# Last gate projections moved into the attention drain, three loads and the x1 reads asked for at other times, and another order of the last tile's normalization

## What was changed

- Of the sixteen fourth-group gate projections, twelve are spread over the 40 steps of head 7, and the last four stand in the first four of the eight passes that held value products alone.
- Parts 1 to 3 of the second gate weights are asked for after the 14th, 15th and 16th normalized tile, not only after the x tiles they waited for.
- The second weights of the odd input projection (w1c[1]) are asked for when tile 15 of layer 0's output projection has its first quarter, not after its last and the tile's additions.
- x1 of tile n+1 is asked for ahead of the store of tile n, not behind it.
- In the last tile the product of PSUM and the post-norm weights no longer waits for the reciprocal deviation. Three quarters are then finished by VectorE, each by one multiply-add into the residual, and one by ScalarE (scale) and GpSimd (add).

```diff
@@ -69,7 +70,7 @@
     out = []
     for h in range(8):
         us = head_units(h + 1) if h < 7 else [("g3", cc, tg, 3) for cc in range(4) for tg in (3, 2, 1, 0)]
-        n, done = len(us), 0
+        n, done = len(us) - (G3_DRAIN if h == 7 else 0), 0
         for hs in range(STEPS_A_HEAD):
             tgt = cum[hs + 1] * n // cum[-1]
             if h == 0:
@@ -77,7 +78,7 @@
             out.append(us[done:max(done, tgt)])
             done = max(done, tgt)
         assert done == n
-    return out + [[] for _ in range(LV)]
+    return out + [[u] for u in us[n:]] + [[] for _ in range(LV - G3_DRAIN)]
 
 
 def g0_bank(cc, tg):
...
@@ -939,6 +943,27 @@
             A.wait_ge(yb_done, 32)
             for n in range(16):
                 s4, rs = 32 + 4 * (n % 4), 64 + 2 * (n % 4)
+                if n == 15:
+                    for dg in range(4):
+                        b, f, d = FL["o1", n, dg]
+                        if dg == 3:
+                            A.wait_ge(psum_done, 16)
+                            A.activation(out=stat[:, rs:rs + 1], in_=stat[:, rs:rs + 1], func=AF.Identity, scale=1.0 / D,
+                                         bias=epsc[:, 0:1]).then_inc(pbias_done, 1)
+                        A.wait_ge(full[b], f)
+                        if dg >= 2:
+                            A.wait_ge(psq_done, 4 * n + dg - 1)
+                        A.activation(out=sqe[dg % 2][:], in_=banks[b], func=AF.Square,
+                                     accum_out=stat[:, s4 + dg:s4 + dg + 1]).then_inc(psq_done, 1)
+                    A.wait_ge(psq_done, 64)
+                    A.wait_ge(pbias_done, 1)
+                    A.activation(out=stat[:, rs + 1:rs + 2], in_=stat[:, s4 + 3:s4 + 4], func=AF.Sqrt, scale=1.0 / D,
+                                 bias=stat[:, rs:rs + 1]).then_inc(pstd_done, 1)
+                    A.wait_ge(ptmp_done, 1)
+                    A.wait_ge(prcp_done, 16)
+                    A.activation(out=tmp1[0][:], in_=tmp1[0][:], func=AF.Copy,
+                                 scale=stat[:, rs + 1:rs + 2]).then_inc(pscl_done, 1)
+                    continue
                 for dg in range(4):
                     b, f, d = FL["o1", n, dg]
                     A.wait_ge(full[b], f)
...
@@ -1251,25 +1278,33 @@
                 V.wait_ge(prcp_done, n + 1)
                 if n == 0:
                     V.wait_ge(gp1_in, 16)
-                if n < 15:
-                    for dg in range(4):
-                        b, f, d = FL["o1", n, dg]
-                        if dg >= 2:
-                            V.wait_ge(padd_done, 4 * n + dg - 1)
-                        V.scalar_tensor_tensor(out=tmp1[dg % 2][:], in0=banks[b], scalar=stat[:, rs:rs + 1],
-                                               in1=gp1[:, dg * 512:(dg + 1) * 512], op0=MUL,
-                                               op1=MUL).then_inc(drained[b], 1)
-                    continue
-                V.wait_ge(xr1_io[n % 3], 32 * (n // 3) + 16)
                 for dg in range(4):
                     b, f, d = FL["o1", n, dg]
-                    sl = slice(dg * 512, (dg + 1) * 512)
-                    V.scalar_tensor_tensor(out=tmp1[dg][:], in0=banks[b], scalar=stat[:, rs:rs + 1], in1=gp1[:, sl],
-                                           op0=MUL, op1=MUL).then_inc(ptmp_done, 1)
                     if dg >= 2:
-                        V.wait_ge(ptmp_done, dg + 1)
-                        V.tensor_tensor(out=xr1[n % 3][:, sl], in0=xr1[n % 3][:, sl], in1=tmp1[dg][:],
-                                        op=ADD).then_inc(pfin_done, 1)
+                        V.wait_ge(padd_done, 4 * n + dg - 1)
+                    V.scalar_tensor_tensor(out=tmp1[dg % 2][:], in0=banks[b], scalar=stat[:, rs:rs + 1],
+                                           in1=gp1[:, dg * 512:(dg + 1) * 512], op0=MUL,
+                                           op1=MUL).then_inc(drained[b], 1)
+
+            for dg in range(4):
+                b, f, d = FL["o1", 15, dg]
+                if dg == 3:
+                    V.tensor_reduce(out=stat[:, rs:rs + 1], in_=stat[:, s4:s4 + 3], axis=mybir.AxisListType.X,
+                                    op=ADD).then_inc(psum_done, 1)
+                V.wait_ge(psq_done, 61 + dg)
+                if dg < 2:
+                    V.wait_ge(padd_done, 59 + dg)
+                V.tensor_tensor(out=tmp1[dg][:], in0=banks[b], in1=gp1[:, dg * 512:(dg + 1) * 512],
+                                op=MUL).then_inc(ptmp_done, 1)
+            V.wait_ge(pstd_done, 16)
+            V.reciprocal(out=stat[:, rs + 1:rs + 2], in_=stat[:, rs + 1:rs + 2]).then_inc(prcp_done, 1)
+            V.wait_ge(prcp_done, 16)
+            V.wait_ge(xr1_io[15 % 3], 32 * (15 // 3) + 16)
+            V.wait_ge(ptmp_done, 4)
+            for dg in (1, 2, 3):
+                sl = slice(dg * 512, (dg + 1) * 512)
+                V.scalar_tensor_tensor(out=xr1[15 % 3][:, sl], in0=tmp1[dg][:], scalar=stat[:, rs + 1:rs + 2],
+                                       in1=xr1[15 % 3][:, sl], op0=MUL, op1=ADD).then_inc(pfin_done, 1)
 
 
         def gpsimd_program():
...
@@ -1290,6 +1325,8 @@
                 G.wait_ge(x_in_s[n % 7], 32)
                 if p == 0:
                     behind_fill(("gpre", 3))
+                else:
+                    G.wait_ge(xn_done, 13 + p)
                 load(wg[1][:, 4 * p:4 * p + 4, :], w0g[1][:, 4 * p:4 * p + 4, :], wg1_in[p])
             behind_fill(("g", 0, 3, 0))
             load(wg[0][:], w0g[2], wg2_in)
@@ -1374,6 +1411,9 @@
             load(w1ct[0][:], w1c[0], w1c_in[0])
             for n in range(16):
                 G.wait_ge(xr0_io[n % 2], 32 * (n // 2) + 16)
+                if n == 15:
+                    behind_fill(("o0", 15, 0))
+                    load(w1ct[1][:], w1c[1], w1c_in[1])
                 for dg in range(4):
                     b, f, d = FL["o0", n, dg]
                     sl = slice(dg * 512, (dg + 1) * 512)
...
@@ -1393,8 +1433,6 @@
                     G.wait_ge(acq_done, gg)
                 G.tensor_tensor(out=acq[:], in0=acq[:], in1=sqs[gg % 2][:], op=ADD).then_inc(acq_done, 1)
 
-            behind_fill(("o0", 15, 3))
-            load(w1ct[1][:], w1c[1], w1c_in[1])
             G.wait_ge(xr0_io[0], 256)
             G.wait_ge(xr0_io[1], 256)
             G.wait_ge(xn1_done, 16)
@@ -1459,13 +1497,13 @@
 
             for n in range(16):
                 G.wait_ge(xr1_io[n % 3], 32 * (n // 3) + 16)
-                for dg in range(4 if n < 15 else 2):
+                for dg in range(4 if n < 15 else 1):
                     b, f, d = FL["o1", n, dg]
                     sl = slice(dg * 512, (dg + 1) * 512)
                     if n < 15:
                         G.wait_ge(drained[b], d)
                     else:
-                        G.wait_ge(ptmp_done, dg + 1)
+                        G.wait_ge(pscl_done, 1)
                     G.tensor_tensor(out=xr1[n % 3][:, sl], in0=xr1[n % 3][:, sl], in1=tmp1[dg % 2][:],
                                     op=ADD).then_inc(padd_done, 1)
 
...
@@ -1594,22 +1632,26 @@
             b, f, d = FL["s", 7, 0, 3]
             Q.wait_ge(full[b], f)
             load(gp1[:], gb_d[3], gp1_in)
-            for n in range(16):
-                if n == 1:
-                    Q.wait_ge(yb_done, 32)
+            def xr1_load(n):
                 if n >= 3:
                     Q.wait_ge(xr1_io[n % 3], 32 * (n // 3))
                 load(xr1[n % 3][:], x1_d[(15 - n) * 128:(16 - n) * 128, :], xr1_io[n % 3])
+
+            xr1_load(0)
+            Q.wait_ge(yb_done, 32)
+            for n in range(16):
+                if n + 1 < 16:
+                    xr1_load(n + 1)
                 if n < 15:
                     Q.wait_ge(padd_done, 4 * n + 4)
                     Q.dma_start(out=out_d[(15 - n) * 128:(16 - n) * 128, :], in_=xr1[n % 3][:]).then_inc(xr1_io[n % 3], 16)
                     continue
-                for dg in range(4):
+                for dg in (1, 2, 0, 3):
                     sl = slice(dg * 512, (dg + 1) * 512)
-                    if dg < 2:
-                        Q.wait_ge(padd_done, 60 + dg + 1)
+                    if dg == 0:
+                        Q.wait_ge(padd_done, 61)
                     else:
-                        Q.wait_ge(pfin_done, dg - 1)
+                        Q.wait_ge(pfin_done, dg)
                     Q.dma_start(out=out_d[0:128, sl], in_=xr1[n % 3][:, sl]).then_inc(out_q[dg], 16)
             Q.wait_ge(xr1_io[0], 32 * 5 + 16)
             Q.wait_ge(xr1_io[1], 32 * 5)
```

## The computation

```python
for layer in (0, 1):
    h = rms_norm(x, ln_pre[layer])              # over D = 2048
    o = even_mixer(h) if layer == 0 else odd_mixer(h)
    x = x + rms_norm(o, ln_post[layer])         # the tail of each layer

def even_mixer(h):                              # layer 0
    q, k, v, u, g = split(h @ w_in)             # 8 heads of 128, 1024 pooled channels, 2048 gates
    a = stick_breaking_attention(q, k, v)       # sigmoid(-q.k), reverse cumulative product, @ v
    po = multiscale_pool(u, pool_w, pool_scale)
    return (concat([a, po]) * silu(g)) @ w_out

def odd_mixer(h):                               # layer 1
    hc, bc, cc, ga, gb, g = split(h @ w_in)
    c_out = bc * conv3(cc * hc)
    d = silu(layer_norm(conv31(ga * sigmoid(gb)) + b))
    return (concat([c_out, d]) * silu(g)) @ w_out
```

## The kernel as it stood

| what | value |
|---|---|
| time, median of 3 runs | 2137.07 us (2133.58 to 2174.5) |
| the profiled execution's own time | 2134.28 us |
| its span on the slowest core | 2133.2 us (others from 2126.2 us) |
| TensorE (PE) busy | 2094.2 us, 98% |
| VectorE, ScalarE, GpSimd busy | 987.9, 637.9, 605.8 us |
| granted TensorE clock, core 1 | 0.998 of full |
| last output stores, 256 KB each | 2.1 us to landing |

### Its profile

One profiled execution on the slowest core, in us unless ns is written; L12 is line 12 of the kernel. 1 busy time (PEld: TensorE's weight loads), 2 busy tenths in 40 slices (PEclk: granted clock), 3 DMA queues, 4 the chain that ended last, 5 costly groups with the idle time before them and its releaser, 6 DMA issues.

```text
span 2133.2 us, 33406 instructions; the slowest of 8 cores (2126.2 to 2133.2 us)
## 1 busy us (share of the span) xinstructions
PE 2094.2 (98%) x11472; PEld 1041.5 (49%) x11472; DVE 987.9 (46%) x1179; ACT 637.9 (30%) x1301; POOL 605.8 (28%) x651
## 2 busy tenths in 40 slices
PE   7899999999999999999999999999999999999998
PEld 4844455555555444444445555544444444444443
DVE  4500177787777687444444343557222332322222
ACT  4511255555554311233332221443000000012221
POOL 0000166666666401133323343400000000003333
PEclk9999999999999999999999999999999999999999
DMA  9841166666677518777674434574322223364434
GB/s 243 200 65 30 23 100 100 102 105 102 97 107 111 81 36 131 173 190 182 192 178 114 110 88 100 123 193 148 70 40 40 40 40 55 69 114 158 151 144 159
DMA packets 237269, 240.30 MB, mean 113 GB/s; under 512 B 185393, under 2 KB 212529, under 8 KB 221361
## 3 DMA queue, kind: packets, MB, share of 16 engines
q1 hardware_dynamic: 213970, 166.34, 29.6%
q0 software_dynamic: 23136, 71.83, 21.3%
HBM read 215.58 MB, written 50.33 MB: 125 GB/s over the span
## 4 chain that ended last, share of the span: by engine, by line
PE 92%; DMA 4%; ACT 1%; DVE 1%; issue 1%; POOL 1%; SPq 0%; ACTq 0%; DVEq 0%; POOLq 0%
PE ps L451 62%; PE ps L727 10%; PE ps L648 10%; PE ps L581 3%; PE ps L551 2%; PE ps L668 2%; DMA ATt<-At 1%; PE ps L498 1%; PE ps L608 1%; DMA xt<-x 1%; PE ps L560 1%; DMA wg<-w0g 1%; DMA xq<-x 0%; DMA R<-xe 0%; ACT sqd L745 0%
## 5 line engine op out<-in xcount | busy, mean ns | idle before, releaser
L451 PE MATMUL ps<-R,w1s 128*128 128x512 bf16 x2048 | 442.2, 379 | 0.0
L451 PE MATMUL ps<-R,wh 128*128 128x512 bf16 x1536 | 376.8, 379 | 0.0
L1320 POOL TENSOR_TENSOR At<-Cr 128x512 bf16<-128x512 f32 (+3 forms) x320 | 288.7, 912 | 265.0 <-DVE Cr L1019 237.6
L451 PEld LDWEIGHTS ps<-R,w1s 128*128 128x128 bf16 x2048 | 200.4, 98 | 241.6
L451 PE MATMUL ps<-R,wg 128*128 128x512 bf16 x1344 | 295.9, 381 | 1.0 <-DVE R L984 1.0
L451 PE MATMUL ps<-R,w1c 128*128 128x512 bf16 x1024 | 224.3, 379 | 1.5 <-DMA R<-xn 1.5
L1019 DVE TENSOR_TENSOR_SCAN Cr<-ps,Cr,msk 128x512 f32<-128x512 f32 (+2 forms) x192 | 208.0, 1083 | 29.0 <-ACT ps L809 10.8
L451 PEld LDWEIGHTS ps<-R,wh 128*128 128x128 bf16 x1536 | 146.0, 98 | 136.6
L809 ACT ACTIVATE ps<-ps 128x512 f32<-128x512 f32 (+3 forms) x320 | 164.9, 520 | 149.9 <-PE ps L551 149.3
L451 PEld LDWEIGHTS ps<-R,wg 128*128 128x128 bf16 x1344 | 131.0, 98 | 156.8 <-issue 3.8
L1019 DVE TENSOR_TENSOR_SCAN Cr<-ps,msk 128x512 f32<-128x512 f32 (+3 forms) x128 | 143.2, 1119 | 101.7 <-ACT ps L809 82.8
(11 more groups left out here) (135 smaller groups left out, 1881.4 us busy)
## 6 DMA issues: line engine op xcount, KB each, us to landing
xr<-x SPq DMA_DIRECT2D x16, 1024.0 KB, 8.0
x1s<-xr SPq DMA_DIRECT2D x16, 1024.0 KB, 4.9
w1s<-w1s POOLq DMA_DIRECT2D x8, 2048.0 KB, 15.3
xr<-x1s SPq DMA_DIRECT2D x16, 1024.0 KB, 6.8
out<-xr SPq DMA_DIRECT2D x15, 1024.0 KB, 4.7
wh<-w0h POOLq DMA_DIRECT2D x32, 384.0 KB, 5.5
xt<-x SPq DMA_DIRECT2D x8, 1024.0 KB, 12.9
xq<-x SPq DMA_DIRECT2D x8, 1024.0 KB, 14.2
```

The lines of the kernel that those rows point to most:

```text
L451: ins = T.matmul(banks[b], lhsT=w[:, dc, c0:c0 + 128], rhs=src[:, dc, tg * 512:(tg + 1) * 512], start=(dc == 0), stop=(dc == 15))
L1320: G.tensor_tensor(out=At[t % 5][:, 0:n], in0=C[:, 512 * c:512 * c + n], in1=C[:, 512 * c + 1:512 * c + 1 + n], op=SUB).then_inc(sub_done, 1)
```

## Measured

Slower: a run takes 0.75% more time than it did.

The changed kernel took 2153.05 us (median of 4 runs, from 2150.34), the kernel before 2136.04 us (median of 4). The ratio is 1.0075, 95% interval 1.0061 to 1.0088: slower by 16 us, where 7 us less had been forecast. Ratios and their intervals here leave out the runs in which the cores of one die ran at a clearly lower granted clock and took longer; medians of runs do not.

A forecast was written before the change was run, and what follows sets the result against it. TensorE, busy for 98% of the span, was taken to bound the kernel. Savings of 1.5 + 3.5 + 1.5 + 3.3 less a 2.5 cost gave 7.3 us, from about 2135 to 2128 us, range 2121 to 2135 us.

The forecast's parts named there:

- the start: Kernel start: TensorE waits 2.3 us for a transposed tile; asking for three second-gate weight parts later should return about 1.5 us.
- The drain of the attention: End of the attention: four projections between value products remove a 2.1 us transpose wait and 1.4 us clock loss, 3.5 us.
- the half-rate stretch: Right behind the attention's last transpose waits: granted clock 0.52 for 3 us, costing about 1.4 us, expected to go.
- new waits in head 7: Head 7, losing four of sixteen projections as cover for its steps: a cost of 2.5 us.
- The layer-1 load: First layer-1 projection: its 1.5 us wait for a transpose goes because its load lands earlier, saving 1.5 us.
- The tail: After the last matmul: a shorter chain with three multiply-adds of 0.69 us, ending near 2127.8, 3.3 us saved.
- The x1 reads: Reads of x1 asked for ahead of stores: the prediction's sum has no term for them.
- The rival I had named: Head 7 bound by its sigmoid, scan and difference chain: over 10 us cost, time 2140 us; no separate chance given.

## Looking back

### Why the prediction was wrong

**The main cause.** Three parts of the second gate weights, 512 KB each, were asked for at 80.0 to 85.1 us instead of 64 to 68 us, and so among the four DMA transposes of the last x tiles (issued from 75.9 to 95.2 us). The transposes slowed from 5.2 to 10.0 us each to as much as 31.1 us, and TensorE, which needs the transposed tiles for the first gate group, waited 23.0 us for them where it had waited 2.3 us (on the slowest core of each kernel). Behind these waits it ran at a granted clock of 0.50 to 0.84 for a while, 3.5 us more by an estimate from these clocks. The first attention scores came 17.0 us later (median of the cores), and the kernel 0.75% slower (16 us). With the deferral alone taken out of the changed kernel it took 2135.02 us, ratio 0.9985 (0.9972 to 0.9998) to the kernel before; the deferral alone, put into the kernel before, made 2155.65 us (ratio 1.0102, 1.0053 to 1.0151). With the same loads in the changed kernel asked for only after the last transpose had landed, every transpose took 3.6 to 5.5 us and the kernel 2130.56 us (ratio 0.9967, 0.9951 to 0.9982). So it was neither the loads being late nor the transposes themselves, but the two being under way together.

**The step that failed: the start.** I had read the 2.3 us wait for a transposed tile as the price of sharing the DMA engines with these loads, and put 1.5 us as what asking later returns. That sharing costs was right: with the loads wholly behind the transposes TensorE waited for none of them, and the first scores came 4.9 us earlier than with the loads at their old time. But I did not follow the loads to their new time. The old requests at 61 to 68 us had ended at 84.5 us, ahead of three of the four transposes: 3703 transpose packets went through in 5 us once the loads had ended, 876 in the 5 us before. The new waits, on the 14th, 15th and 16th normalized tile, are the same events that release the transposes of three of these tiles. That is in the program, and the two packet counts were in the trace of the kernel before. The sum had 1.5 us saved here, and the runs showed 17.0 us lost. The Trainium skill ("DMA: Bandwidth & Descriptors", Rules for kernel authors) says that transfers issued by different engines run on the same 16 DMA engines and interleave. The trace agrees: packets of both queues share these 5 us windows, and a transpose packet is under way for 297 ns in the worst of them against 23 ns with no such load.

**The drain of the attention: half right.** I had expected the wait for the last transposes (2.1 us) and the half-rate stretch behind it (1.4 us) to go, 3.5 us, against 2.5 us of new waits in head 7. The waits for those transposes did go. But in head 7 TensorE then waited 3.2 us for scans, 1.6 us for a gated product and 0.9 us for evictions, 5.7 us where it had waited 2.2 us for evictions: 3.5 us of new waits, not 2.5. That the scan waits come from the longer bare runs of steps between whole projections fits the trace; the runs do not separate it from other reasons. From the first scores to pooling the time grew by 1.9 us (median of the cores), and the low clock that I had counted in full appears on only three of eight cores before. With the deferral taken out, moving the four projections back from the drain to head 7 made that stretch 1.7 us shorter. Attention and pooling together grew by 1.5 us in the mean of the cores (828.8 to 830.3 us), where I had put 1.0 us saved.

**The layer-1 load: right in kind.** I had put 1.5 us on moving the second layer-1 weights ahead. The wait for the last transpose of layer 0's output went, on all eight cores; the stretch shortened by 1.0 us. I had taken the 1.5 us of the slowest core, but the median of the cores had waited 0.85 us. It is the same overlap with the other sign: before, this load was asked for at 1093.5 us and landed in 12.6 us, and the transpose issued at 1099.1 us took 8.8 us. After, the load had landed (asked for at 1108.2 us, 9.3 us) when the transpose was issued at 1119.3 us, which took 3.8 us.

**The tail: right in kind, too large.** I had put 3.3 us and it saved 2.1 us (9.4 to 7.3 us from the last matmul to the end). I took 0.69 us for each of the three multiply-adds. They took 3.08 us together instead of 2.07: 752, 747 and 1753 ns. The slow one started while GpSimd's own addition (2144.7 to 2146.5 us) was running; the second had started just ahead of it and was not slowed. The kernel before had the like in its chain: an addition of the same size that started beside one of GpSimd took 1.75 us, and I had read only the later one with nothing beside it, 0.69 us:

```profile
2127.88 1.75 DVE xr L1271
```

No run had the GpSimd addition taken away, so this cause is read from the trace and not shown.

**The x1 reads** gave nothing that the trace shows, as I had assumed by leaving them out of the sum: the last stretch, from the first of the last projections on, shortened by 2.1 us, which is what the tail saved.

**The rival I had named** (head 7 bound by its chain, over 10 us) was not what happened: the waits there are 5.7 us in all.

### What to carry to other kernels

Before a load is moved, list what will be under way on the DMA engines at its new time, transposes above all, and read from the trace how a transpose does beside a load and without one. A load that is not urgent belongs wholly ahead of a run of DMA transposes or wholly behind it, as the two loads moved here show, one each way; a wait that also releases a transpose is a bad place to hang it on. Taking work as cover from one stretch to fill another's gap only pays if the first keeps its engines fed.

### What the runs showed of the hardware

A DMA transpose of 512 KB landed in 3.6 to 5.5 us with no load beside it, and took up to 31.1 us beside three loads of 512 KB. That is far more than the added bytes: 1.5 MB at the 190 GB/s of the window with 3703 packets would be 8 us (an estimate). In the worst 5 us the engines counted as more than busy (1.51) at 32 GB/s.

A few load packets are enough: at 105 to 110 us their queue was at 6.5%, and a transpose packet was still under way for 297 ns. On all sixteen cores of the two kernels in which the deferral slowed the transposes, they were back at more than half their full rate within 1 us of the end of the core's own last load packet (between 96 and 113 us, differently on each core), and at no time from 93 us to then. That speaks against the loads of neighbouring cores as what keeps them slow, though no run had the deferral on one core alone. Why a few packets do this stays open, and so does whether a load from SyncE's queue would do the same. The effect varies: with one program one core waited 5.0 us and another 20.3 us.
